# Deferred norm scales, one pass for rank rows and memory queries, and column-half stage ends in a two-layer encoder

**Trace summary.** How to read it: one execution, slowest core, us unless ns; L and a number is a source line. 1 busy time by engine, 2 the same in 40 slices (tenths; PEclk the granted TensorE clock), 3 DMA queues, 4 the chain that set the end, 5 groups by cost and what they waited for, 6 DMA issues and landing times.

```text
span 1199.2 us, 11542 instructions
## 1 busy us (share of the span) xinstructions
PE 862.1 (72%) x5104; PEld 407.1 (34%) x5104; DVE 235.7 (20%) x430; ACT 166.7 (14%) x342; POOL 12.8 (1%) x9
## 2 busy tenths in 40 slices
PE   7999989473876574746689999865665656565656
PEld 6677553121522121212257655421212221222222
DVE  2334252010011010101026443410101010101012
ACT  2234211000000000000026331100000000000002
POOL 0300000000000000000000000000000000000000
PEclk9999989787888887878899999997878787878789
DMA  9984569999999999999998019999999999999996
GB/s 350 269 302 163 206 248 427 428 427 427 421 427 427 427 428 428 427 427 427 412 300 345 28 32 398 409 429 428 428 428 427 427 428 428 427 427 427 427 421 246
DMA packets 78262, 444.01 MB, mean 370 GB/s; under 512 B 31872, under 2 KB 41216, under 8 KB 55552
## 3 DMA queue, kind: packets, MB, share of 16 engines
q1 hardware_dynamic: 77488, 441.83, 90.4%
q10 hardware_dynamic: 720, 1.39, 0.3%
HBM read 442.15 MB, written 1.05 MB: 370 GB/s over the span
## 4 chain that ended last, share of the span: by engine, by line
DMA 48%; PE 45%; DVE 3%; issue 2%; ACT 1%; SPq 1%; DVEq 0%; ACTq 0%
DMA ring<-in_moe_w 47%; PE ps L741 12%; PE ps L745 7%; PE ps L619 5%; PE ps L655 4%; PE ps L878 4%; PE ps L941 2%; PE ps L810 2%; PE ps L727 1%; PE ps L628 1%; PE ps L647 1%; PE ps L638 1%; PE ps L700 1%; PE ps L677 1%; PE ps L605 1%
## 5 line engine op out<-in xcount | busy, mean ns | idle before, releaser
L741 PE MATMUL ps<-ring,work 128*32 128x512 f32 x2048 | 259.4, 665 | 170.6 <-DMA ring<-in_moe_w 162.1
L745 PE MATMUL ps<-ring,work 128*32 128x512 f32 x1024 | 139.8, 703 | 109.4 <-DMA ring<-in_moe_w 106.7
L741 PEld LDWEIGHTS ps<-ring,work 128*32 128x32 f32 x2048 | 77.1, 121 | 341.8 <-issue 341.7
L745 PEld LDWEIGHTS ps<-ring,work 128*32 128x32 f32 x1024 | 37.6, 126 | 199.8 <-issue 191.1
L1513 DVE TENSOR_TENSOR xres<-xres,ps 128x512 f32<-128x512 f32 x64 | 44.0, 687 | 286.1 <-PE ps L810 286.1
L1506 DVE TENSOR_TENSOR work<-work,ps 128x512 f32<-128x512 f32 x16 | 11.0, 688 | 274.1 <-PE ps L741 274.1
L619 PE MATMUL ps<-ring 128*128 128x384 f32 x192 | 63.7, 489 | 0.0
L727 PE MATMUL ps<-xs,work 128*128 128x512 f32 x112 | 54.1, 628 | 10.1 <-issue 9.5
L810 PE MATMUL ps<-work 128*128 128x512 f32 x128 | 59.2, 605 | 0.0
L655 PE MATMUL ps<-ring 128*128 128x512 f32 x120 | 54.1, 598 | 0.0
L1155 ACT COPY work<-ps 128x512 f32<-128x512 f32 x32 | 18.8, 586 | 235.6 <-PE ps L745 235.6
(11 more groups left out here) (217 smaller groups left out, 656.3 us busy)
## 6 DMA issues: line engine op xcount, KB each, us to landing
ring<-in_moe_w SPq DMA_DIRECT2D x190, 2048.0 KB, 31.9
ring<-in_w_out SPq DMA_DIRECT2D x4, 2048.0 KB, 17.9
ring<-in_na_w_in SPq DMA_DIRECT2D x6, 1024.0 KB, 12.0
ring<-in_gla_w_in SPq DMA_DIRECT2D x1, 6144.0 KB, 19.8
ring<-in_na_w_in SPq DMA_DIRECT2D x1, 4096.0 KB, 19.7
ring<-in_moe_w SPq DMA_DIRECT2D x4, 1024.0 KB, 23.8
ring<-in_na_rpb SPq DMA_DIRECT2D x12, 192.0 KB, 5.6
ring<-in_gla_w_in SPq DMA_DIRECT2D x6, 384.0 KB, 4.5
```

The source lines that it names most:

```text
L741: return pe.matmul(ps[32 * e:32 * e + 32, 4 + m, :], xsel[:, k, 32 * e:32 * e + 32], w, start=k == 0, stop=k == KC - 1, tile_position=(0, ...
L745: return pe.matmul(ps[32 * e:32 * e + 32, 6 + half, :], actT[:, j, 32 * e:32 * e + 32], w, start=j == 0, stop=j == 3, tile_position=(0, 32 ...
```

**Starting point.**

| what | value |
|---|---|
| device time, median of 3 | 1201.1 us (1200.58 to 1205.04) |
| the profiled execution: time, span | 1201.04 us, 1199.2 us |
| TensorE matmul busy | 862.1 us (72%) |
| VectorE, ScalarE busy | 235.7 us, 166.7 us |
| moved by the transfers | 444.01 MB, mean 370 GB/s |
| chain that ended last | DMA 48%, PE 45%, DVE 3% |

**Reference program.**

```python
mem_n = rms_norm(mem, mem_norm)
for i in range(2):
    h = rms_norm(x, norm_mix[i])
    mkv = mem_n @ w_mem_kv[i]                 # memory keys and values
    u = h @ (na_w_in[0], gla_w_in[0])[i]      # q, k, v, [gate g, rank r_f, r_b,] memory queries mq
    mix = (neighbourhood_attention, gla)[i]   # GLA decay: log_sigmoid(r @ gate_up + bias) / 16
    att = memory_attention(mq, mkv)
    x = x + concatenate([mix, att]) @ w_out[i]
    # top 1 of 4 groups, top 2 of its 8 experts: (silu(xi @ w1) * (xi @ w3)) @ w2
    x = x + hierarchical_moe(rms_norm(x, norm_ffn[i]), ...)
return rms_norm(x, final_norm)
```

**Modification.** Memory tokens are loaded alone first and transposed unscaled; their scale is applied to keys (through a diagonal and a matmul with ones) and values, and to the memory columns on GpSimd for layer 1. The norm before GLA is likewise applied to its projections. Rank and memory-query projections become one pass by token rows, then small transposes. The last group's last two w2 slices come in column halves, with half the scatter, the adds and the squares in between; `second_halves` squares the other half and takes the root. After the rank rows come the first query and key blocks and the transposes, then the decay matmuls, then the other blocks. Two warming matmuls are added in the routing, three at the start on zeros; those at the end of the last group and of layer 0's experts go. The v and gate weights of GLA load as two transfers, and slots 0, 4 and 6 are released singly.

```diff
-ORDER = (..., (3, 9, 0, 1, 2, 7, 10, 8, 4, 6, 5))
+ORDER = (..., (3, 9, 0, 1, 2, 7, 10, 8, 6, 4, 5))
-                 5: (ring_used, 6), 0: (ring_used, PRE0), 6: (ring_used, PRE0), 9: (rt_mm[0], 2)}
+                 5: (ring_used, 6), 0: (ring_used, PRE0 - 1), 6: (ring_used, PRE0), 9: (rt_mm, 2)}
-        free1 = {3: (ring_used, B1 + 3), 9: (ring_used, B1 + 3), 0: (ring_used, B1 + 8), 1: (ring_used, B1 + 8),
+        free1 = {3: (ring_used, B1 + 3), 9: (ring_used, B1 + 3), 0: (v_mm, 1 + 2 * TT), 1: (ring_used, B1 + 8),
...
-                        if g == NQ - 1 and f == FILLS - 1:
...
+                        if g == NQ - 1 and f >= FILLS - 2:
+                            slot, half = main[l].slots[n0 + f], f - (FILLS - 2)
+                            dst = half_columns(slot)
+                            src = w2v[l][:, g * E4:g * E4 + E4, 2 * D:4 * D].rearrange(
+                                "p e (j n) -> p j e n", j=2)[:, :, :, half * 512:half * 512 + 512]
+                            for j in range(2):
+                                sp.dma_start(dst[:, j], src[:, j]).then_inc((half_in[2 * l + half], ring_in[slot])[j], 16)
...
-            sp.dma_start(vgw1, rows(win1, MIX, 3 * MIX)).then_inc(ring_in[0], 16)
+            sp.dma_start(vw1, rows(win1, MIX, 2 * MIX)).then_inc(ring_in[0], 16)
+            sp.dma_start(gw1, rows(win1, 2 * MIX, 3 * MIX)).then_inc(ring_in[1], 16)
...
             def route(l):
...
                 pick(0, range(4, 8))
+                keep_warm(2, NBANK[i][1])
                 positions1(l)
...
-                            keep_warm(2, 2)
...
+                    for half in range(2):
+                        slot, there = rn.fill(pair, n0 + 10 + half)
+                        w = half_columns(slot)
+                        for j in range(2):
...
+                                t = down(2 + j, half, e, w[:, j, e, :])
...
+                        pe.wait_ge(rn.sig.yb_ready, c * 2 + half + 1)
+                        scatter(rn, half)
...
-                if l == 0:
-                    keep_warm(2, 2)
...
+            for _ in range(3):
+                pe.matmul(ps[:, 7, :], zeros[:, 0:P], zeros, start=True, stop=True)
             pe.wait_ge(s_cst, 16)
-            keep_warm(2, 7)
-            transposes(0, mem_tokens)
-            transposes(1, xs)
+            pe.wait_ge(s_mem, 16)
+            for a in range(TT):
+                transpose_tile(0, mem_tokens, a, NBANK[0][a])
+            keep_warm(1, 7)
...
-            transposes(3, xs)
+            for a in range(TT):
+                pe.wait_ge(first.added, NQ * 4 - 1 + a)
+                transpose_tile(3, xres, a, NBANK[3][a])
             pe.wait_ge(n_hT, TT * 4)
             arrived(landed_r)
...
+            for a in range(TT):
+                for k in range(KC):
+                    t = pe.matmul(ps[:, 5 + a, 0:288], hT1[:, k, a * P:(a + 1) * P], rw1[:, k, :], start=k == 0, stop=k == KC - 1)
+                t.then_inc((rq_mm, ring_used)[a], 1)
...
+            qk_rows(0, 0)
...
+            qk_rows(0, 1).then_inc(gq_mm, 1)
             pe.wait_ge(r_cp, 1)
...
-            table(ACT.Sqrt)
-            norm(5)
+            second_halves(1)
+            for a in range(TT):
+                act_e.wait_ge(fin_ready, 2 * a + 1)
+                nc.scalar.mul(fin[:, a, 0:512], fin[:, a, 0:512], st[:, 58 + a:59 + a]).then_inc(fin_first, 1)
```

More of the change, by code:

```diff
@@ L166, in build @@
         rT = xs[:, :, :].rearrange("p a d -> p (a d)")[:, 1792:2048]
+        rq1 = cut(work, 0, TT, 288)
+        tok_r, tok_v, tok_o = (st[:, i:i + TT] for i in (54, 16, 20))
         hTs, mixTs = (hT0, hT1), (mixT0, mixT1)
@@ L227, in build @@
         n_hT = sem("normed")
[L228 to L232, removed]
+        kv_mm = sem("memkv_mm")
+        kv_cp = sem("memkv_cp")
+        v_mm = sem("v_mm")
+        v_cp = sem("v_cp")
+        mq_cp = sem("mq_cp")
         qk_mm, qk_cp = sem("qk_mm"), sem("qk_cp")
@@ L266, in build @@
         sel_a0 = sem("first_group_tile0_selected")
-        rt_mm = [sem(f"logits{i}") for i in range(2)]
+        rt_mm = sem("logits")
         rt_d = sem("exp_in")
         rt_e = sem("exp_out")
-        rt_m = [sem(f"routed{i}") for i in range(2)]
-        rt_p = [sem(f"positions{i}") for i in range(2)]
-        rt_n = [sem(f"rounds{i}") for i in range(2)]
+        rt_m = sem("routed")
+        rt_p = sem("positions")
+        rt_n = sem("rounds")
         again = [sem(f"positions_kept_and_last_group_selected_again{i}") for i in range(2)]
-        half_in = [sem(f"last_slice_first_half_in{i}") for i in range(2)]
+        half_in = [sem(f"third_slice_half{i % 2}_in{i // 2}") for i in range(4)]
         class Quads:
@@ L307, in slot_view, with half_columns @@
             return ring[:, slot * SLOT:(slot + 1) * SLOT]
+        def half_columns(slot):
+            return slot_view(slot).rearrange("p (j e n) -> p j e n", j=2, e=E4)
         def region(slot, off, n, k):
@@ L330, in build @@
                  for j in range(3)] for t in range(2)]
-        vgw1 = region(0, 0, 2 * MIX, KC)
+        vgw1 = ring[:, 0:KC * 2 * MIX].rearrange("p (w k n) -> p w k n", w=2, k=KC)
+        vw1, gw1 = vgw1[:, 0], vgw1[:, 1]
         wo_src = [[w_out[l][512 * i:512 * i + 512, :].rearrange("(c p) n -> p c n", p=P) for i in range(2)]
@@ L355, in build @@
         landed_qk1 = [(ring_in[3], count[3] + 16 * 8), (ring_in[9], count[9] + 16 * 4)]
-        landed_vg = (ring_in[0], count[0] + 16)
+        landed_vw, landed_gw = (ring_in[0], count[0] + 16), (ring_in[1], count[1] + 16)
         landed_wo1 = [(ring_in[6], count[6] + 32), (ring_in[4], count[4] + 16)]
-        for slot, n in ((6, 2), (3, 8), (9, 4), (0, 1), (4, 1)):
+        for slot, n in ((6, 2), (3, 8), (9, 4), (0, 1), (1, 1), (4, 1)):
             count[slot] += 16 * n
@@ L606, in mem_kv @@
                                       start=k == 0, stop=k == KC - 1)
-                t.then_inc(kv_mm[l], 1)
+                t.then_inc(kv_mm, 1)
                 if l == 0:
+                    for a in range(TT):
+                        pe.wait_ge(s_diag0, a + 1)
+                        t = pe.matmul(ps[:, 3, a * P:(a + 1) * P], ones, diag0[:, a, :], start=True, stop=True)
+                    t.then_inc(s_rbc0, 1)
                     pe.wait_ge(s_memv, 16)
                 for a in range(TT):
+                    if l == 0 and a == 1:
+                        transposes(1, xs)
                     for k in range(KC):
@@ L649, in weighted, with out_proj @@
                 t.then_inc(at_o, 1)
-            def out_proj(l, a, chunks, last):
+            def out_proj(l, a, chunks, last, first=6):
                 for c in chunks:
@@ L656, in out_proj @@
                                       wow[l][c // 4][:, c % 4, 512 * half:512 * half + 512],
-                                      start=c == 6, stop=c == last)
+                                      start=c == first, stop=c == last)
                 return t
@@ L714, in route, with scatter @@
                 pick(0, range(4, 8))
+                keep_warm(2, NBANK[i][1])
                 positions1(l)
+            def scatter(rn, half):
+                for a in range(TT):
+                    pe.matmul(ps[:, 4 + 2 * a + half, :], selwT[:, a, :], yb[:, half * 512:half * 512 + 512],
+                              start=True, stop=True).then_inc(rn.sig.scattered, 1)
             def quad(rn, l, c, pick_count, pair, n0, sel_count, sliced=()):
@@ L777, in quad @@
                 if 2 in sliced:
[L778 to L781, removed]
-                            keep_warm(2, 2)
-                            w = slot_view(rn.fill(pair, n0 + 8 + j)[0])
+                    for j in range(2):
+                        w = landed(8 + j)
                         for half in range(2):
[L785 to L788, removed]
                             for e in range(E4):
@@ L791, in quad @@
                                 t = down(j, half, e, w[:, o:o + 512])
-                            if (j, half) == (3, 0):
-                                t.then_inc(rn.sig.down_half, 1)
                         t.then_inc(rn.ring_used, 1)
-                else:
-                    ws = [landed(8 + e) for e in range(E4)]
                     for half in range(2):
-                        for j in range(4):
+                        slot, there = rn.fill(pair, n0 + 10 + half)
+                        w = half_columns(slot)
+                        for j in range(2):
+                            if j == 0:
+                                pe.wait_ge(half_in[2 * l + half], 16)
+                            else:
+                                pe.wait_ge(rn.ring_in[slot], there)
                             for e in range(E4):
[L800 to L803, removed]
+                                t = down(2 + j, half, e, w[:, j, e, :])
+                        t.then_inc(rn.ring_used, 1)
                         if half == 0:
```

(176 more changed lines are left out.)

132 lines of the change are left out of this document (76 added, 56 removed).

**Forecast.** Transfers were taken to bound the kernel while experts run, TensorE the attention stages. Terms of 3.5 + 2.5 + 2.5 + 0.5 = 9 us gave 1192 us, 8 times in 10 between 1185 and 1199 us.

**Outcome.**

| what | before | after |
|---|---|---|
| device time, median of 8 | 1201.47 us (1200.58 to 1205.04) | 1197.54 us (1195.25 to 1199.32) |
| the profiled execution: time, span | 1201.04 us, 1199.2 us | 1195.76 us, 1193.9 us |
| TensorE matmul busy | 862.1 us | 866.6 us |
| VectorE, ScalarE busy | 235.7 us, 166.7 us | 237.2 us, 171.5 us |
| chain that ended last | DMA 48%, PE 45%, DVE 3% | DMA 51%, PE 38%, DVE 5% |

A forecast was written before the change was run, and what follows sets the result against it.

The forecast's parts named there:

- Transfers bind the experts, and time saved in an attention stage is time saved at the end: Expert stages: transfers bound them, near 428 GB/s; TensorE time saved in attention before releasing expert slots counts about one for one.
- Opening: Start of kernel: memory projections start near 10 us instead of 16.14 us; x transposes take back 2.2 us, 3.5 us remain.
- Between the layers: From last expert weights to probability transposes: earlier, shorter rank and query pass saves TensorE 7 us, about 2.5 us remain.
- begins hardly earlier: GLA stage: VectorE's decay chain, 628.60 to 669.07 us, gains little because two 3.5 us query and key blocks precede decay matmuls.
- 7 us saved: Between the layers: TensorE would reach the probability transposes 7 us earlier; about 2.5 us remains, the rest becomes a wait.
- Warm picks: Routing of the layers: the warming matmuls speed the picks and give 0.5 us.
- End: After the last weights, 12.2 us: half of scatter, add and squares leaves the path, gaining about 2.5 us.
- The way to end slower: After layer 0, without warming matmuls: rows and first query blocks at half rate cost 15 us, giving 1207 us; slower 0.08.

**Why the prediction was right in direction and wrong in size.**

The main cause of the outcome: between the layers the change saves TensorE's time, but in the GLA stage it places two query and key blocks ahead of the decay matmuls and so delays the serial decay chain of VectorE and ScalarE, which takes over the stage. With those two blocks, and the wait for their weights, moved behind the decay matmuls, and nothing else changed, the kernel took 1190.73 us against 1200.70 us before, a ratio of 0.9912 where the change as made has 0.9966. So the order alone gives back 6.5 us, and the change would have gained 10.6 us instead of 4 us.

The forecast was the sum of four terms: 3.5 us in the opening, 2.5 us between the layers, 2.5 us at the end and 0.5 us from the warming matmuls in the routing ("warm picks"). In the two profiled executions the lead of 5.3 us adds up from 2.5 us (opening), 2.2 and 1.4 us (routing of the two layers), 0.7 us (experts), a loss of 2.4 us (between the layers) and 0.9 us (end). That the time fell inside the stated range was partly luck: warm picks that gave more than their term hid a part of the loss between the layers. With the 0.5 us forecast for them it would have been near 1199 us, the edge of the range (an estimate). The outcome held likeliest, faster by over 0.5% (0.74), did not come; it was 0.34%.

- **Transfers bind the experts, and time saved in an attention stage is time saved at the end: held.** The lead at the first expert matmuls of layer 1 was 4.3 us and at its last weights 4.4 us.
- **Opening, forecast 3.5 us: 2.5 us.** The memory projections began at 10.82 us (16.14 us before), near the estimate of 10 us. The forecast took 2.2 us for the transposes of x, which move into the projections, off that lead; by its own numbers 16.14 - 10 - 2.2 is 3.9 us and not 3.5 us. Of the 5.3 us that were gained, the projections gave back 2.2 us: they now hold the transposes of x (2.0 us) and matmuls that spread the memory scale (0.6 us), of which the sum had only the former. The query projection then waited 0.38 us for its weights.
- **Between the layers, forecast 2.5 us gained: 2.4 us lost. This is the step that failed.** It said that the decay chain "begins hardly earlier", and that TensorE, reaching the probability transposes only 2.1 us after that chain, would keep 2.5 us of the 7 us saved. Counted from the last expert weights, the chain began not a little earlier but 2.7 us later: 26.1 us after them instead of 23.4 us. By the forecast's own terms it would have been 21.8 us: 6 us up to the rank pass, 7.7 us for the pass, 7.0 us for the two blocks, and 1.1 us for the decay matmuls. Of the 4.3 us more, the rank pass began at 7.35 us, not 6 us, and took 8.03 us, not 7.7 us; the small transposes behind it, 1.2 us, were not in the sum; and the first block waited 1.28 us for weights that the old order had time to wait for. A chain 2.7 us later uses up the 2.1 us of slack and more; TensorE idled 3.29 us ahead of the transposes and 1.20 us for value copies. The rows gave the warning: with 2.1 us of slack on the serial chain, there was no room for 7 us of other matmuls ahead of its first operand. With the two blocks behind the decay matmuls the chain began 10.75 us after the rank pass instead of 18.73 us, and TensorE came to the transposes without a wait.
- **Two figures of that term do not follow from its rows.** 6 us instead of 11.5 us ahead of the rank pass and 7.7 us instead of 10.8 us in it save 8.6 us, and only 7 us were counted, with nothing said of the rest; and at the rate of sixteen 256-column matmuls in 7.17 us, sixteen of 288 columns take 8.1 us, not 7.7 us.
- **The clock behind that wait: not foreseen.** After the idle stretch 16 records of score and value matmuls ran at half rate and cost 1.6 us. With warming matmuls put into the wait, the groups were back at 1.1 us from 1.9 us; the end time moved by less than its uncertainty.
- **Warm picks, forecast 0.5 us: about 2 us.** Alone on the kernel before they gave 2.2 us (1.0 to 3.4 us); taken out of the changed kernel they cost 1.7 us, with an interval from nothing to 3.3 us. The term was not taken from the granted clock, which in the kernel before was 0.50 over the last picks of layer 0 (4.5 us) and 0.61 over those of layer 1 (3.7 us). At full rate that would be some 2.2 and 1.4 us less, an estimate from these figures, and as much as the lead grew there in the two profiles.
- **End, forecast 2.5 us: 0.9 us.** From the last w2 matmuls to the last computing instruction the time fell from 9.1 to 6.95 us, a gain of 2.1 us, near the forecast. But the stores then took longer, 4.3 us from that instruction to the end of the span against 3.1 us. The changed kernel issues its two stores 0.7 us apart, the kernel before 1.4 us apart; they landed 3.0 and 3.8 us after their issue, against 2.7 and 2.6 us. All profiles agree: 4.3 to 4.4 us in the four with the changed kernel's end, 3.1 us in the two with the old one. That the closer issue is what costs is argued, not shown.
- **The way to end slower, a half clock after layer 0 without its warming matmuls: did not happen.** The granted clock was 1.00 from the last weights of layer 0 to the wait.

The windows over the last picks of the kernel before, where the granted clock is the third number from the right:

```profile
167.00:171.50 4.50, 4.38 (x20) 4.34 (x20) 1.32 (x3) 0.00 (x0) 0.00 (x0) 0.50 1.01 433
...
756.90:760.60 3.70, 3.68 (x20) 3.67 (x20) 0.92 (x2) 0.00 (x0) 0.00 (x0) 0.61 1.00 425
```

The timeline of the changed kernel's end, with the last multiplications and the two stores:

```profile
1188.26 1.32 ACT L1399 ACTIVATE ring<-ring,st 128x512 f32<-128x512 f32 x2
...
1188.58 0.75 DVE L1775 SCALAR_TENSOR_TENSOR ring<-xres,st,tail 128x512 f32<-128x512 f32 x1
1188.99 0.36 SPq L565 DMA_DIRECT2D out<-ring  x1
1189.70 0.36 ACTq L1402 DMA_DIRECT2D out<-ring  x1
```

And of the kernel before:

```profile
1194.76 0.36 SPq L547 DMA_DIRECT2D out<-ring  x1
1194.84 1.29 DVE L1660 SCALAR_TENSOR_TENSOR ring<-xres,st,tail 128x1024 f32<-128x1024 f32 x1
1196.16 0.36 ACTq L1304 DMA_DIRECT2D out<-ring  x1
```

The Trainium skill, "Perfetto Trace Analysis", section Optimization Strategy, advises to find the gaps on the engine that limits a stretch, to see what it waits for, and to let that start sooner or end faster. Here the gap was 3.29 us ahead of the probability transposes, its releaser VectorE, and starting VectorE's chain sooner closed it, as the advice has it.

**What to carry to other kernels.**

When an engine that works without a pause is made faster, look first for the serial chain of the other engines that runs beside it, and for how far ahead of its use that chain ends: here 2.1 us, which was all that TensorE could gain as long as the chain did not begin earlier. Issue the chain's first operand before independent work, even if the engine then takes a short wait for it; here 0.23 us of idle time on TensorE bought 6.5 us. Size a clock effect by the granted clock of several executions, not by one trace.

**What was not expected of the hardware.**

Warming matmuls keep the clock only in part of the executions. Four profiles have the same two of them, 1.88 us, in the same place between the routing picks. The 16 matmul records of the picks behind them took 2.05, 2.51, 3.08 and 3.29 us in layer 0, although three of the four kernels (all but the one with 3.08 us) are the same up to there, and 2.05, 2.54, 2.05 and 2.05 us in layer 1. Without the warming they took 3.78 us in layer 0 in both profiles.

An idle stretch of only 3.29 us, between the value projections and the probability transposes, after 23 us of work at a granted clock of 1.00, was followed by half rate for the 16 records behind the transposes. In the profile of the changed kernel without the warm picks the same 3.29 us were followed by half rate on the transposes too, 1.94 us against 1.07 us.

The Trainium skill, "TensorE: Matmul & The Clock Gate", Part 1, says that the activity gate on TensorE's clock passes half of the pulses or all of them, and no fraction between. The trace agrees where a window lies wholly in one state, 0.50 and 1.00. Values between are means of windows in which the rate changed: of the 2.51 us of picks above, the first half has a granted clock of 1.00 and the second half 0.56, and the 3.29 us of picks, cut in three, have 0.78, 0.50 and 0.50.
